# Four more homes for streamed weights, and an earlier place for five pieces of work

## What was changed

It changes no arithmetic. Raw homes go from 4, 7, 10 to 4, 9, 12 and 14: two slices of the modulation ring join from the second stage on, and the two slices of `gates` from a fourth. Unit 0 is loaded ahead of all modulation pieces, its parts are split earlier, and unit 1's high part comes later. The first turn of the modulation columns comes between the two groups of a spread. TensorE runs `swkv` ahead of `state(6)`, and `swkv1`'s low part moves ahead of `dt_x(6)`. The first half of `merged` is turned between the two units of `branch_a1`. The high parts of the first up units move up on ScalarE.

```diff
-RAW_STAGES = [(0, RAW), ((UNIT["gate_a00"] + RAW) // RAW * RAW, RAW + 3)]
-RAW_STAGES.append((RAW_STAGES[1][0] + 2 * RAW_STAGES[1][1], RAW + MORE_RAW))
+RAW_STAGES = [(0, RAW), ((UNIT["gate_a00"] + RAW) // RAW * RAW, RAW + 5)]
+RAW_STAGES.append((RAW_STAGES[1][0] + 2 * RAW_STAGES[1][1], RAW + 8))
+RAW_STAGES.append((RAW_STAGES[2][0] + RAW_STAGES[2][1], RAW + 10))
...
-        raw_units = [raw[:, n] for n in range(RAW)] + [area[:, 0], area[:, 1], area[:, 2], swb[:], maps[:, 0], maps[:, 1]]
+        raw_units = [raw[:, n] for n in range(RAW)] + [area[:, 0], area[:, 1], area[:, 2], ring[:, 2], ring[:, 3],
+                                                       swb[:], maps[:, 0], maps[:, 1], gates[:, 0], gates[:, 1]]
...
             x_tiles(range(4, KT))
+            weights(0)
             for q in range(MIX_PIECES):
                 mix_piece(q)
-                if q in (1, 5):
-                    weights(q // 4)
+                if q == 5:
+                    weights(1)
...
-                    sp.wait_ge(*((S["scored"], 2), (S["scored"], 4), (S["scored"], 6), (S["pv_done"], 2),
-                                 (S["da_turned"], 2), (S["da_turned"], 3))[RAW_SLOT[n] - RAW])
+                    sp.wait_ge(*((S["scored"], 2), (S["scored"], 4), (S["scored"], 6), (S["ada_cols"], len(ADA_SUMS)),
+                                 (S["ada_cols"], len(ADA_SUMS)), (S["pv_done"], 2), (S["da_turned"], 2), (S["da_turned"], 3),
+                                 (S["merged"], 2), (S["merged"], 2))[RAW_SLOT[n] - RAW])
...
                 if c % 4 == 3:
                     mm.then_inc(S["root_spread"], 1)
-            mix_turn(0)
+                if c == 3:
+                    mix_turn(0)
...
             rows_job("swq", own_tokens)
             turn(9)
-            state(6)
 
             buffer_free("swkv")
...
             mm.then_inc(S["unit_done"], 2)
+            state(6)
             rows_job("q", own_tokens)
...
             whole_rows_job("branch_a0", a_tiles)
-            whole_rows_job("branch_a1", a_tiles)
+            whole_rows_job("branch_a1", a_tiles, range(0, 1))
...
             merged_turn(0)
+            whole_rows_job("branch_a1", a_tiles, range(1, 2))
...
+            next_hi()
             act.wait_ge(S["sq_fed"], 3)
             root(rms[:, 1, :], square_sums[:, :, 0], D, S["root_ready"])
             mix_taken(0)
-            next_hi()
...
             window_hi(1)
-            next_hi()
             for k in range(2, KT):
                 mix_taken(k)
+                if k == 2:
+                    next_hi()
                 window_hi(k)
...
-            hi_to("branch_a1")
+            hi_to("branch_a0", 2)
...
                 if h == 0:
+                    hi_to("branch_a1")
                     take("rows_mix", gate_mix_rows, T, ACT.Copy)
...
-            hi_to("out0", 6)
+            hi_to("out1")
             x1_square(0)
...
                 if k == 4:
-                    hi_to("out0", 7)
+                    hi_to("up0", 1)
                 if k == 6:
-                    hi_to("out1")
+                    hi_to("up0", 2)
...
+            lo(0)
             dve.wait_ge(S["root_ready"], 1)
...
-                if k == 0:
-                    lo(0)
...
-                if k == CONV_LAG - 1:
+                if k == CONV_LAG:
                     lo(1)
...
             conv(9)
+            lo_to("swq", 2)
             dt_x(6)
...
-            gated("a", 1)
+            lo_to("branch_a0", 2)
...
                 if h == 0:
+                    lo_to("branch_a1", 1)
+                    gated("a", 1)
                     lo_to("branch_a1")
```

More of the change, by code:

```diff
@@ L271, in build @@
         raw_s = [S[f"raw_in{n}"] for n in range(RAW + MORE_RAW)]
+        ring_loads, mix_loads = len(ADA_SUMS) * ADA_PIECES // ADA_RING, MIX_PIECES // MIX_BUFFERS
         ada_s = [S[f"ada_in{n}"] for n in range(ADA_RING)]
         acc_free = [S["acc_free0"], S["acc_free1"]]
+        raw_signals = ([(signal, 0) for signal in raw_s[0:7]] + [(ada_s[2], ring_loads), (ada_s[3], ring_loads)]
+                       + [(signal, 0) for signal in raw_s[7:10]] + [(mix_s[2], mix_loads), (mix_s[3], mix_loads)])
         def raw_before(n):
@@ L290, in raw_loaded @@
         def raw_loaded(n):
-            return raw_s[RAW_SLOT[n]], 16 * RAW_LOAD[n]
+            signal, loads = raw_signals[RAW_SLOT[n]]
+            return signal, 16 * (loads + RAW_LOAD[n])
         def lo_ready(n):
@@ L458, in rows_job, with whole_rows_job @@
                     mm.then_inc(S["unit_done"], 1)
-            def whole_rows_job(name, tiles):
+            def whole_rows_job(name, tiles, part=range(0, 2)):
                 units = UNITS_OF[name]
-                buffer_free(name)
-                for i, n in enumerate(units):
+                if part[0] == 0:
+                    buffer_free(name)
+                for i in part:
+                    n = units[i]
                     pe.wait_ge(*raw_loaded(n))
```

## The program it belongs to

```python
mod = (c @ ada_w[l] + ada_b[l])[:, None, :]
shift_mix, scale_mix, gate_mix, shift_mlp, scale_mlp, gate_mlp = jnp.split(mod, 6, axis=-1)
h = rms_norm(x, norm_mix_g[l]) * (1.0 + scale_mix) + shift_mix
(da_q, da_k, da_v, sw_q, sw_k, sw_v,
 ssm_z, ssm_xbc, ssm_dt, gate_logits) = _split(h @ w_in[l], IN_SPLITS)
...
o_a = differential_attention(da_q, da_k, da_v, lam, da_subln_g[l], lam_init)
o_b = sliding_window_attention(sw_q, sw_k, sw_v, sw_sinks[l])
o_c = mamba2_ssd(ssm_z, ssm_xbc, ssm_dt, ...)
...
merged = g_a * (o_a @ w_a) + g_b * (o_b @ w_b) + g_c * (o_c @ w_c)
x = x + gate_mix * (merged @ w_out[l])
h = rms_norm(x, norm_mlp_g[l]) * (1.0 + scale_mlp) + shift_mlp
x = x + gate_mlp * (jnp.square(jax.nn.relu(h @ w_mlp1[l])) @ w_mlp2[l])
return rms_norm(x, final_norm_g)
```

## Baseline

| what | value |
|---|---|
| time, median of 3 runs | 538.22 us (535.79 to 539.01) |
| the profiled execution's own time | 537.45 us |
| its span, slowest core (core 6; all: 529.6 to 535.5) | 535.5 us |
| TensorE (PE) busy | 500.7 us, 94% of the span |
| VectorE (DVE) busy | 386.9 us, 72% |
| ScalarE (ACT) busy | 284.6 us, 53% |
| GpSimd (POOL) busy | 92.4 us, 17% |
| TensorE on the chain that ended last | 69% of the span |
| DMA on that chain | 12% |
| read from HBM | 114.87 MB, 215 GB/s over the span |

### Its profile

The page is one execution under the profiler, slowest core; times in us unless marked ns, Lnnn a source line. Parts: engine busy times, 40 slices in busy tenths (PEclk is TensorE's granted clock), DMA queues, the critical chain, the costliest instruction groups (busy, mean ns, idle before and its releaser), DMA issues.

```text
span 535.5 us, 7192 instructions; the slowest of 8 cores (529.6 to 535.5 us)
## 1 busy us (share of the span) xinstructions
PE 500.7 (94%) x2782; PEld 408.1 (76%) x2782; DVE 386.9 (72%) x467; ACT 284.6 (53%) x385; POOL 92.4 (17%) x39
## 2 busy tenths in 40 slices
PE   0989999999999998999999999999999979999984
PEld 0857778888889886987888887776975758888863
DVE  2476568788987769728658625477797779999785
ACT  4443544723323226536425457357854589888573
POOL 0000432561724216401312014000000000000000
PEclk9979999999999999999999999999999999999999
DMA  8997733268563363537774414437769989999991
GB/s 251 331 334 237 267 118 119 86 200 265 168 225 118 122 236 130 183 118 238 261 241 124 159 40 144 171 110 244 267 215 305 345 279 295 321 352 340 304 349 44
DMA packets 32288, 115.85 MB, mean 216 GB/s; under 512 B 3584, under 2 KB 4224, under 8 KB 32128
## 3 DMA queue, kind: packets, MB, share of 16 engines
q1 hardware_dynamic: 31248, 112.00, 62.9%
q10 hardware_dynamic: 1008, 3.41, 2.2%
HBM read 114.87 MB, written 0.52 MB: 215 GB/s over the span
## 4 chain that ended last, share of the span: by engine, by line
PE 69%; DMA 12%; DVE 10%; ACT 4%; issue 2%; SPq 2%; POOL 0%; DVEq 0%; ACTq 0%
PE acc L437 28%; PE acc L456 17%; PE acc L803 8%; DMA area<-w_stream 5%; DMA raw<-w_stream 4%; DVE w_lo L1350 4%; ACT w_hi L971 2%; DMA maps<-w_stream 2%; PE st L560 2%; PE st L786 1%; DVE ring L1394 1%; PE tr L545 1%; PE st L492 1%; PE acc L664 1%; PE st L477 1%
## 5 line engine op out<-in xcount | busy, mean ns | idle before, releaser
L404 POOL TENSOR_TENSOR w_lo<-raw,w_hi 128x1024 fp32r<-128x1024 f32 x35 | 92.2, 2646 | 243.0 <-ACT w_hi L971 243.0
L971 ACT ACTIVATE w_hi<-raw 128x1024 fp32r<-128x1024 f32 x100 | 103.8, 1058 | 44.0 <-DMA raw<-w_stream 20.0
L456 PE MATMUL acc<-w_hi,h_hi 128*128 128x512 f32 x248 | 100.6, 405 | 6.9 <-DVE w_lo L1350 3.7
L1350 DVE TENSOR_TENSOR w_lo<-raw,w_hi 128x1024 fp32r<-128x1024 f32 x65 | 85.6, 1344 | 27.1 <-ACT w_hi L971 26.3
L456 PE MATMUL acc<-w_hi,h_lo 128*128 128x512 f32 x248 | 97.0, 391 | 0.0
L456 PE MATMUL acc<-w_lo,h_hi 128*128 128x512 f32 x248 | 96.7, 390 | 0.0
L437 PE MATMUL acc<-h_hi,w_hi 128*128 128x512 f32 (+1 forms) x240 | 76.3, 394 | 0.2 <-DVE w_lo L1350 0.2
L437 PE MATMUL acc<-h_lo,w_hi 128*128 128x512 f32 (+1 forms) x240 | 74.1, 385 | 0.0
L437 PE MATMUL acc<-h_hi,w_lo 128*128 128x512 f32 (+1 forms) x240 | 74.1, 385 | 0.0
L456 PEld LDWEIGHTS acc<-w_hi,h_hi 128*128 128x128 f32 x248 | 46.6, 188 | 21.4 <-issue 8.6
L456 PEld LDWEIGHTS acc<-w_hi,h_lo 128*128 128x128 f32 x248 | 46.5, 188 | 10.2
(11 more groups left out here) (291 smaller groups left out, 698.2 us busy)
## 6 DMA issues: line engine op xcount, KB each, us to landing
raw<-w_stream SPq DMA_DIRECT2D x100, 512.0 KB, 6.0
ring<-ada_pieces SPq DMA_DIRECT2D x32, 512.0 KB, 5.9
area<-w_stream SPq DMA_DIRECT2D x30, 512.0 KB, 9.0
maps<-w_stream SPq DMA_DIRECT2D x16, 512.0 KB, 11.0
area<-x_t SPq DMA_DIRECT2D x8, 512.0 KB, 9.2
ring<-mix_pieces SPq DMA_DIRECT2D x8, 512.0 KB, 15.9
swb<-w_stream SPq DMA_DIRECT2D x8, 512.0 KB, 9.1
gates<-mix_pieces SPq DMA_DIRECT2D x4, 512.0 KB, 15.9
```

Of the source, the lines that this page charges most:

```text
L404: pool.tensor_tensor(w_lo[:, split_slot(n)], raw_unit(n), w_hi[:, split_slot(n)].bitcast(F32), ALU.subtract).then_inc(S["lo_pool"], 1)
L456: mm = pe.matmul(result(name)[:, 0:HALF], tile_of(x, k), wt[:, split_slot(n), w], start=i == 0 and kk == 0 and t == 0, stop=n == units[-1] ...
L971: act.activation(w_hi[:, split_slot(n)], raw_unit(n), ACT.Copy).then_inc(S["hi_ready"], 1)
L1350: tt(w_lo[:, split_slot(n)], raw_unit(n), w_hi[:, split_slot(n)].bitcast(F32), ALU.subtract).then_inc(S["lo_dve"], 1)
```

## On the chip

Faster: a run takes 0.95% less time than it did.

The changed kernel took 531.22 us (median of 6 runs, 530.96 to 533.57) against 536.85 us (6 runs, 535.79 to 539.01) of the kernel before, measured beside it: a ratio of 0.9905, with a 95% interval of 0.9885 to 0.9925. That is 5.6 us off, where 3.6 us were forecast. The forecast counted from the 538.22 us of the three runs made before it; from 536.85 us its step of 3.6 us leads to 533.2 us.

The account below looks back on a forecast made before the run. Between head and tail the kernel was taken as bound by TensorE, busy 94% of the span, so only its gaps could change. The terms summed as -1.0 + 1.0 - 3.6 = -3.6 us, or 534.6 us, range 531.0 to 538.6 us.

Parts of the forecast that it names:

- the down stage: From 483 to 529 us, a gap of 2.1 us: the longer lead of the transfers takes back 1.3 us.
- the first conv block: A modulation turn stood idle 1.46 us; with the copy ahead of unit 1's high part, 1.0 us comes back.
- a loss at swkv: With swkv first, the state's step no longer fills the wait for late transfers and splits: 1.0 us more.
- unit 0 and its parts: At the start, unit 0 ahead of the first modulation pieces only swaps transfers of equal size: 0.
- The first gap: From 388 to 408 us, 1.1 us of gaps: homes let transfers run further ahead, 0.7 us back.
- The turn inside the last branch: From 408 to 420 us, 0.8 us of gaps: the turn takes 0.6 us of them.
- The up units' earlier high parts: From 420 to 436 us, 2.3 us of gaps: the first up units' earlier high parts take 1.0 us.
- My strongest way to slower: Two more high parts ahead of the residual's squares hold ScalarE, stretching the norm's chain; swkv's wait grows too: 541 us.
- the 346 GB/s of DMA: From 388 us on: homes let transfers run ahead where DMA wasn't full, but can't add to 346 GB/s where it was.

## Afterwards

### Why the prediction was wrong, and where it was right

The forecast was 534.6 us, a gain of 3.6 us (0.7%), with no change beyond 1% as the likeliest outcome. The kernel took 531.2 us, at the lower edge of the stated range, and gained 5.6 us (0.95%), clear of noise. The main cause of the gain is three separate waits of TensorE that the change took away, of about equal size: the last transfers in the down stage (1.63 us of the median core's 4.95), the first conv block (1.45, of which 0.9 is shown to be ScalarE's order), and ScalarE's order between the norm and the first up units (1.41). The forecast named all three, but charged a loss at swkv that did not come; that charge is most of what it missed.

**swkv, forecast 1.0 us slower: wrong, the stage up to it is 0.3 us faster, swkv's own stretch 0.1.** The step that failed is the one which held that swkv's weights come late, from the same transfers and splits, and that with swkv first the state's step would no longer fill the wait for them. No transfer was late: in the kernel before, on core 6, swkv's high parts had ended by 204.52 us, and swkv began at 210.43, 0.15 us after one low part, which VectorE made behind the product for the state's step. The change moves that low part ahead of the product. The diff showed the line; I left it out of the sum. With that one line taken out of the changed kernel, swkv stood idle for 4.06 us instead of 0.91, and the stretch took 18.4 to 20.7 us instead of 15.2 to 16.4. So the direction of the charge is right for the new order without the line, and the line cancels it. It does little more: where the kernel before waited 1.4 to 1.6 us at swkv, the changed one waits up to 0.9 there and 1.1 to 1.3 at q's last unit, again for a low part on VectorE.

**The first conv block, forecast 1.0 us faster: right in its mechanism, it gave 1.45.** Unit 1's high part held up the copy behind it on ScalarE; with unit 1's parts put back, the block's loop took 28.80 us on its best core instead of 27.89 with the copy first on the same chip, which is the 0.9. The Trainium skill states, in "TensorE: Matmul & The Clock Gate", section "Architectural detail: the array is 16× 32×32, not 1× 128×128", that ScalarE's queue is strictly first in, first out; the trace agrees, with the copy at 33.91 us right behind a high part that had itself waited 0.55 us for data. The first matmul also came 0.47 us earlier, where I had put 0 for unit 0 and its parts. Which of the moves ahead of that matmul gave the 0.47 was not tried.

I also left out the clock. Where the high part is ahead of the copy, 10 of 24 profiled cores fell to the 1.2 GHz level in this block; where it is behind, 1 of 40. The core that ended last before the change was such a core: its loop took 31.6 us, that of the other seven 28.8 to 28.9. It is tempting to explain by this why the times, which are those of the slowest core, moved by 5.6 us and the median core by 4.95. That is not shown, and the record gives it little support: in 20 further executions of the kernel before on two other chips, of 538.0 to 541.4 us, the slowest core had a mean clock of 0.993 or less in 6, with a median time of 539.5 us, and of 0.995 or more in 14, with 539.2.

**The first gap, around 388 to 408 us, forecast 0.7 us from the new homes: it gave 0.0.** The gap's two waits, 0.5 and 0.4 us, end with a low part on VectorE, before and after alike. DMA at 0.77 of its time looked like missing data, but a share of busy time doesn't say who is waited for.

**The turn inside the last branch, forecast 0.6 us: it gave 0.1 to 0.2.** The forecast's row came from the slowest core, where TensorE stood idle for 0.82 us; core 4 showed 1.10 us, and core 0 no such wait at all. From branch_a0 to the turn of x1 these two slow cores took 22.0 and 22.3 us and the other six 21.3 to 21.5; after the change all eight take 21.2. The long wait belongs to the homes and not to the turn: with the new homes alone all eight cores took 21.31 to 21.35, and with the old homes and the turn moved one core of sixteen still took 22.0, behind a high part that a late transfer released. The turn's own part is the step from 21.3 to 21.2.

**The up units' earlier high parts, forecast 1.0 us: it gave 1.41.** With these high parts alone put back, the whole 1.41 us came back (15.7 us instead of 14.3 from the norm's reciprocal to the first hidden turn, on every core). My strongest way to slower, that they would hold up the norm's squares until late transfers land, did not happen: from the first turn of x1 to the reciprocal the step is 0.00.

**The down stage, forecast 1.3 us from a longer lead: it gave 1.63.** With the new homes alone the stage took 38.7 us on every core, with the old ones 40.0 to 41.1 on the first chip and 40.6 to 43.1 on the others. The homes alone made the kernel faster by a ratio of 0.9932 (0.9908 to 0.9957), and the moves alone by 0.9944 (0.9922 to 0.9966). I had let the 346 GB/s of DMA bound this term. It is no ceiling: with the old homes one core moved 396 GB/s from 515 to 520 us. And the homes need no higher rate: DMA is kept full earlier (a share of 1.00 instead of 0.95 in the stage ahead), so on the two cores compared the stream ends before 515 us instead of after 520, and the last high parts wait for TensorE and not for data.

Together: 1.3 us too much at swkv, 0.45, 0.4 and 0.3 us too little for the three real gains, and 1.1 us too much for the first gap and the turn. That is 1.35 us net, from the forecast's 3.6 to the median core's 4.95. That the sum came as near as it did is in part luck: the terms that were too large hid those that were too small.

What stays open is whether the old homes would take back part of what the up order gives. With the old homes, the moves gave a ratio of 0.9944, and 0.9962 (0.9948 to 0.9977) with the up units' high parts put back as well, on two different chips with overlapping intervals.

### What to carry to other kernels

Price a reordering with all the lines that feed the moved work: here one line on another engine turned a loss of over 3 us into a gain of 0.1. When a wait goes, look for the next one behind it. More buffers for a weight stream pay where the chain behind a wait ends in a transfer, not where DMA merely has idle time. An instruction that waits for data, put ahead of a short copy on the same engine, delays whatever hangs on the copy.

### What the runs showed of the hardware

A short wait of TensorE can cost more than its length. After 3.0 to 4.1 us of idleness at swkv all eight cores showed a lowered clock, and core 4's matmuls took 0.41 us instead of 0.28 at a granted clock of 0.50. At the first conv block waits of 1.5 and 1.8 us, among small matmuls, were followed by a granted clock of 0.50 on some cores, and by none on others of the same run. The Trainium skill describes such a fall to the cold clock in waits for data, in "TensorE: Matmul & The Clock Gate", section "HAM oscillation — how this bites in real kernels"; the clock of 0.50 behind swkv's wait agrees, while its example is of longer waits than those at the first conv block.

The length of a stage bound by DMA varies between cores, where that of a stage bound by TensorE does not: with the old homes and all moves it was 40.6 to 41.8 us on one chip, and with the new homes 38.7 us on every core of every run.

A subtraction on VectorE lasted longer beside one on GpSimd that had begun before it. A low part that takes 1.21 us on VectorE elsewhere took 3.36 us in the kernel with swkv1's low part put back, and 3.43 us at q's last unit in the changed kernel; both times it ended 1.1 us after GpSimd's. This is read from the traces alone; no run took GpSimd's subtraction away.
